# Expert stage: the routing chain in another order, and the two norms behind the stage by 128 rows inside its last step

### What does this kernel compute?

```python
h2 = modulate(rms_norm(x, norm_ffn_g), sh_ffn, sc_ffn).reshape(b * s, d)
y = moe_ffn(h2, w_router, b_router, w_e_gate, w_e_up, w_e_down, w_sh_gate, w_sh_up, w_sh_down)
return x + g_ffn * y.reshape(b, s, d)
...
def moe_ffn(h, ...):
    scores = sigmoid(h @ w_router)
    _, idx = top_k(scores + b_router, TOP_K)          # 8 of 64
    wts = take_along_axis(scores, idx, axis=-1)
    wts = wts / sum(wts, -1) * ROUTE_SCALE
    ...  # tokens sorted by expert into blocks of rows, swiglu of each block, added back by token
    return swiglu(h, w_sh_gate, w_sh_up, w_sh_down) + routed[:n]
...
first_block: return rms_norm(x, final_norm_g)
...
second_block: h = concatenate([meta, x], axis=1)
mixer_sublayer: hn = rmsnorm(h, g_mix); z = hn @ w_in
```

### What does the change do?

1. The store of x and the first weight fetches are issued inside the block of the norm, not in one of their own ahead of it.
2. In the routing chain, the eight groups of transposes that turn the activations back into rows (and the copies out of PSUM, now all on ScalarE and from `ps_d`) move from ahead of the router's scores to behind them, between the pieces of blocks 0 and 1. The low halves of the activations go to slots 3 and 4 of `w_hi` for blocks 0 to 3. The router's weights are rounded in the middle of the activations. The weights of the slots (`slot_weight`) are made in four pieces in and before the rounds, the low half of weight unit 2 comes later, and so do both `turn_hidden` and `down` of blocks 0 and 1.
3. The rows of gains, the meta tokens and x are loaded during the last blocks. The step that ends the stage now holds also the load of the expert rows in four parts, the residual and both norms, by 128 rows, with the multiply by the inverse root and by the final gain in one instruction. The blocks that did this are gone, and the second mixer begins with the turn of `xn_2`; its two tables are loaded beside that turn, whose jobs come in another order.

```diff
-    with nc.Block() as block:
...
+    def keep_and_fetch(sp):
+        sp.dma_start(scratch["x_kept"].rearrange("(t p) d -> p t d", p=P), x[:]).then_inc(x_kept.sem, 16)
+        for n in range(len(units)):
+            w, part = units[n]
+            row = 0 if w == 0 else 1 + order[w - 1][1]
+            if before(n) is None:
+                sp.dma_start(w_raw[:, slot(n), :], a["e_w"][row, part]).then_inc(w_in[slot(n)].sem, 16)
...
-                [(0, T, 0, lambda k: keep["gain_ffn"][:, k:k + 1], lambda k: keep["shift_ffn"][:, k:k + 1])])
+                [(0, T, 0, lambda k: keep["gain_ffn"][:, k:k + 1], lambda k: keep["shift_ffn"][:, k:k + 1])],
+                first=keep_and_fetch)
...
+    x_lo_all = w_hi[:, 3:5, :].rearrange("p s (k n) -> p (s k) n", n=S)
...
+    meta = core.sb("meta", [META, D], high=True)
+    stat = core.sb("rows_stat", [P, 4, 2 * T + 1])
+    rows = core.alias(h2, "token_rows", [P, T, D], F32)
+    gate_row, final_row = core.alias(lists, "gate_row", [P, D], F32), core.alias(pick, "final_g", [P, D], F32)
+    junk = core.alias(w_raw, "rows_junk", [P, D], F32)
+    xn = keep["xn_2"] = core.alias(w_hi, "xn_2", [P, T + 1, D], F32)
...
             sp.dma_start(wr[:], dram_rows(a["w_router"], 0, E)).then_inc(consts_in.sem, 16)
...
             sp.dma_start(rt[:], a["k_route"]).then_inc(consts_in.sem, 16)
-            sp.wait_ge(rows_out_act.sem, KD // 2)
-            sp.wait_ge(rows_out_dve.sem, KD // 2)
+            sp.wait_ge(rows_out.sem, KD)
             sp.dma_start(scratch["h2_rows"].rearrange("(t p) d -> p t d", p=P), h2r[:]).then_inc(rows_kept.sem, 16)
...
             sp.dma_start(scratch["slot_weights"].rearrange("(t p k) o -> p t (k o)", p=P, k=TOPK), wk[:]) \
...
                     unit_used(sp, before(n))
...
                         .then_inc(w_in[slot(n)].sem, 16)
+            sp.wait_ge(route_dve.sem, step["tables"])
+            sp.dma_start(gate_row[:], scratch["gate_rows"][1].partition_broadcast(P)).then_inc(gains_in.sem, 16)
+            sp.dma_start(final_row[:], a["final_norm_g"].partition_broadcast(P)).then_inc(gains_in.sem, 16)
+            sp.dma_start(meta[:], a["meta"]).then_inc(gains_in.sem, 16)
+            sp.wait_ge(x_turned.sem, NB - T)
+            sp.dma_start(x[:], scratch["x_kept"].rearrange("(t p) d -> p t d", p=P)).then_inc(x_back.sem, 16)
+            for s in range(NO):
+                sp.wait_ge(stored[s].sem, 16 * len(range(s, NB, NO)))
+            sp.wait_ge(out_done.sem, 2 * NB)
+            for t in range(T):
+                sp.dma_start(rows[:, t, :], scratch["expert_rows"][t * P:(t + 1) * P, :]).then_inc(part_in[t].sem, 16)
...
+            def rows_back(k):
+                if k == 0:
+                    act.wait_ge(x_kept.sem, 16)
+                act.wait_ge(rows_turned.sem, k + 1)
+                nc.scalar.activation(h2r[:, :, k * P:(k + 1) * P], ps_d[:, k % 2, :].rearrange("p (t d) -> p t d", t=T),
+                                     ACT.Copy).then_inc(rows_out.sem, 1)
             for k in range(KD):
+                if k == 4:
+                    act.wait_ge(consts_in.sem, 48)
+                    nc.scalar.activation(wr_hi[:], wr[:], ACT.Copy).then_inc(route_act.sem, 1)
                 nc.scalar.activation(x_hi[:, k, :], h2[:, k, :], ACT.Copy).then_inc(x_hi_done.sem, 1)
-                if k % 2:
-                    if k == 1:
-                        act.wait_ge(x_kept.sem, 16)
-                    act.wait_ge(rows_turned.sem, k + 1)
-                    nc.scalar.activation(h2r[:, :, k * P:(k + 1) * P], ps_x[:, S:2 * S].rearrange("p (t d) -> p t d", t=T),
-                                         ACT.Copy).then_inc(rows_out_act.sem, 1)
-            act.wait_ge(consts_in.sem, 48)
-            nc.scalar.activation(wr_hi[:], wr[:], ACT.Copy).then_inc(route_act.sem, 1)
             high(0)
...
             nc.scalar.activation(scT[:], ps_x[0:E, 0:S], ACT.Copy).then_inc(route_act.sem, 1)
...
             nc.scalar.activation(sc[:], ps_x[:, S:S + T * E].rearrange("p (t e) -> p t e", t=T), ACT.Sigmoid) \
...
             high(2)
+            rows_back(0)
+            rows_back(1)
             act.wait_ge(route_pe.sem, step["a_turned"])
...
             silu(0)
-            hidden_high(0)
+            for k in range(2, 6):
+                rows_back(k)
             silu(1)
+            rows_back(6)
+            rows_back(7)
             act.wait_ge(route_pe.sem, step["lists_mm"])
             nc.scalar.activation(lists[:, 0, :], ps_x[0:NR, 0:S], ACT.Copy).then_inc(route_act.sem, 1)
+            hidden_high(0)
             out(0)
...
             out(1)
...
                         high(n)
             out(NB - 1)
...
+            def square(i):
+                r = slice(0, META if i == META_AT else P)
+                if i == META_AT:
+                    act.wait_ge(gains_in.sem, 48)
+                    act.wait_ge(varied.sem, b_var + 1)
+                elif i < T:
+                    act.wait_ge(added.sem, i + 1)
+                else:
+                    act.wait_ge(finished.sem, i - T + 1)
+                act.wait_ge(squared.sem, b_sq + square_at[i])
+                nc.scalar.activation(junk[r, :], meta[:] if i == META_AT else x[:, i % T, :], ACT.Square,
+                                     accum_out=stat[r, 0, i:i + 1]).then_inc(squared.sem, 1)
+            def root(i):
+                act.wait_ge(varied.sem, b_var + var_at[i] + 2)
+                nc.scalar.activation(stat[:, 2, i:i + 1], stat[:, 1, i:i + 1], ACT.Sqrt).then_inc(rooted.sem, 1)
+            def scale(t):
+                i, r = (META_AT, slice(0, META)) if t == T else (T + t, slice(0, P))
+                act.wait_ge(inverted.sem, inv_at[i] + 1)
+                nc.scalar.activation(xn[r, t, :], meta[:] if t == T else x[:, t, :], ACT.Copy,
+                                     scale=stat[r, 3, i:i + 1])
+            square(META_AT)
+            square(0)
+            square(1)
+            root(0)
+            root(META_AT)
+            square(2)
...
+            square(T + 1)
+            root(T)
...
+            scale(2)
+            root(T + 3)
+            scale(3)
+            scale(T)
...
-            dve.wait_ge(x_kept.sem, 16)
             for k in range(KD):
-                dve.wait_ge(rows_turned.sem, k + 1)
-                if k % 2 == 0:
-                    nc.vector.tensor_copy(h2r[:, :, k * P:(k + 1) * P], ps_x[:, 0:S].rearrange("p (t d) -> p t d", t=T)) \
-                        .then_inc(rows_out_dve.sem, 1)
+                if k == 4:
+                    dve.wait_ge(route_act.sem, step["wr_hi"])
+                    nc.vector.tensor_tensor(wr_lo[:], wr[:], wr_hi[:].bitcast(F32), ALU.subtract).then_inc(route_dve.sem, 1)
                 dve.wait_ge(x_hi_done.sem, k + 1)
-                nc.vector.tensor_tensor(x_lo[:, k, :], h2[:, k, :], x_hi[:, k, :].bitcast(F32), ALU.subtract) \
+                nc.vector.tensor_tensor(x_lo_all[:, k, :], h2[:, k, :], x_hi[:, k, :].bitcast(F32), ALU.subtract) \
                     .then_inc(x_lo_done.sem, 1)
-            dve.wait_ge(route_act.sem, step["wr_hi"])
-            nc.vector.tensor_tensor(wr_lo[:], wr[:], wr_hi[:].bitcast(F32), ALU.subtract).then_inc(route_dve.sem, 1)
...
                 ins = nc.vector.scalar_tensor_tensor(sel[:, 1, t, :], sel[:, 0, t, :], ct[:, t:t + 1], mask[:, t, :],
...
             ins.then_inc(route_dve.sem, 1)
-            multiply(0)
             link(nc.vector.tensor_tensor(sc[:], sc[:], mask[:], ALU.mult))
...
             for t in range(T):
-                ins = nc.vector.tensor_scalar(sc[:, t, :], sc[:, t, :], total[:, 1, t:t + 1], 2.5, ALU.mult, ALU.mult)
-            link(ins)
+                nc.vector.tensor_scalar(sc[:, t, :], sc[:, t, :], total[:, 1, t:t + 1], 2.5, ALU.mult, ALU.mult)
             link(nc.vector.tensor_scalar(sel[:, 0], sel[:, 0], -1.0, None, ALU.add))
-            for t in range(T):
+            def slot_weight(t):
                 link(nc.vector.tensor_tensor(pick[:, 0], sel[:, 0, t, :].unsqueeze(1).to_broadcast([P, TOPK, E]),
...
                 ins = nc.vector.tensor_reduce(wk[:, t, :], pick[:, 1], AX, ALU.add)
-                if t < T - 1:
+                if t == T - 1:
+                    ins.then_inc(route_dve.sem, 1)
+                else:
                     link(ins)
-            ins.then_inc(route_dve.sem, 1)
...
             for s in range(1, 4):
...
             link(ins)
-            low(2)
-            hidden_low(0)
             dve.wait_ge(route_pe.sem, step["excl_mm"])
...
             link(nc.vector.tensor_scalar(excl[:, 0:3], off[0:E, :], excl[:, 3:4], None, ALU.add))
...
+            multiply(0)
+            low(2)
+            slot_weight(0)
             multiply(1)
+            slot_weight(1)
             dve.wait_ge(route_act.sem, step["lists"])
-            rounds(0, 2)
+            rounds(0, 1)
+            hidden_low(0)
+            rounds(1, 2)
             hidden_low(1)
-            rounds(2, 5)
```

(193 more changed lines are left out.)

27 lines of the change are left out of this document (removed).

### Where does the old version spend its time?

How to read it: one execution, slowest core, us unless ns; L and a number is a source line. 1 busy time by engine, 2 the same in 40 slices (tenths; PEclk the granted TensorE clock), 3 DMA queues, 4 the chain that set the end, 5 groups by cost and what they waited for, 6 DMA issues and landing times. The chain is left out here.

```text
span 4144.4 us, 47081 instructions
## 1 busy us (share of the span) xinstructions
PE 3796.9 (92%) x18652; PEld 3118.2 (75%) x18652; DVE 2441.3 (59%) x3754; ACT 1721.3 (42%) x1967; POOL 684.8 (17%) x390
## 2 busy tenths in 40 slices
PE   7998987679999999929969977999999999999999
PEld 5887866468787878828757666787888887888887
DVE  3463444678888888843457452898666634444444
ACT  3332422268888888832223232233333332222222
POOL 0002000067767767600000000000000000000000
PEclk9998778789999999969979688999999999999999
DMA  5352023267777787822112031344455455555554
GB/s 183 132 179 75 1 70 109 92 221 246 255 251 257 235 265 248 256 94 95 54 47 61 1 102 61 108 133 136 153 188 185 156 200 200 199 188 197 189 197 173
DMA packets 261386, 641.63 MB, mean 155 GB/s; under 512 B 49104, under 2 KB 162528, under 8 KB 218288
## 3 DMA queue, kind: packets, MB, share of 16 engines
q1 hardware_dynamic: 216800, 599.61, 41.3%
q0 software_dynamic: 44368, 39.01, 4.5%
HBM read 673.51 MB, written 125.33 MB: 193 GB/s over the span
## 5 line engine op out<-in xcount | busy, mean ns | idle before, releaser
L1643 DVE TENSOR_TENSOR w_lo<-w_raw,w_hi 128x2048 fp32r<-128x2048 f32 x288 | 653.0, 2290 | 124.0 <-ACT w_hi L1552 123.9
L1552 ACT ACTIVATE w_hi<-w_raw 128x2048 fp32r<-128x2048 f32 x288 | 543.8, 1918 | 67.6 <-DMA w_raw<-in_e_w,over_rows 60.6
L2552 DVE TENSOR_TENSOR w_lo<-w_raw,w_hi 128x2048 fp32r<-128x2048 f32 x128 | 293.2, 2291 | 353.2 <-ACT w_hi L2489 353.0
L2489 ACT ACTIVATE w_hi<-w_raw 128x2048 fp32r<-128x2048 f32 x128 | 245.3, 1916 | 528.4 <-DMA w_raw<-in_peer_u 282.7
L1267 PE MATMUL ps_peer<-peer_xT_hi,w_hi 128*128 128x512 f32 x1024 | 408.9, 399 | 4.5 <-DVE w_lo L2552 4.5
L1267 PE MATMUL ps_peer<-w_hi,coef_hi 128*128 128x512 f32 x1024 | 399.2, 390 | 3.6 <-DVE coef_lo L2649 3.6
L1269 PE MATMUL ps_peer<-peer_xT_hi,w_lo 128*128 128x512 f32 x1024 | 399.9, 391 | 0.0
L1268 PE MATMUL ps_peer<-peer_xT_lo,w_hi 128*128 128x512 f32 x1024 | 399.6, 390 | 0.0
L1268 PE MATMUL ps_peer<-w_lo,coef_hi 128*128 128x512 f32 x1024 | 399.1, 390 | 0.0
L1269 PE MATMUL ps_peer<-w_hi,coef_lo 128*128 128x512 f32 x1024 | 398.9, 390 | 0.0
L1783 PE MATMUL ps_gu<-w_hi,h2T_hi 128*128 128x512 f32 x792 | 322.0, 407 | 0.7 <-DVE w_lo L1643 0.7
(11 more groups left out here) (491 smaller groups left out, 7664.6 us busy)
## 6 DMA issues: line engine op xcount, KB each, us to landing
w_raw<-in_e_w SPq DMA_DIRECT2D x195, 1024.0 KB, 7.0
w_raw<-in_peer_u SPq DMA_DIRECT2D x64, 1024.0 KB, 5.9
w_raw<-in_peer_v SPq DMA_DIRECT2D x64, 1024.0 KB, 4.9
acts<-act_out SPq DMA_DIRECT2D x64, 512.0 KB, 6.6
gates<-gate_tile SPq DMA_DIRECT2D x8, 4096.0 KB, 15.2
act_back<-acts SPq DMA_DIRECT2D x64, 512.0 KB, 5.8
gates_back<-gates SPq DMA_DIRECT2D x64, 512.0 KB, 7.0
w<-in_w_in SPq DMA_DIRECT2D x60, 512.0 KB, 4.8
```

The source lines that it names most:

```text
L1552: nc.scalar.activation(w_hi[:, slot(n), :], w_raw[:, slot(n), :], ACT.Copy).then_inc(hi_done.sem, 1)
L1643: nc.vector.tensor_tensor(w_lo[:, slot(n), :], w_raw[:, slot(n), :], w_hi[:, slot(n), :].bitcast(F32), ALU.subtract).then_inc(lo_done.sem, 1)
L2489: nc.scalar.activation(w_hi[:, n % 2, :], w[:, n % 2, :], ACT.Copy).then_inc(w_hi_done.sem, 1)
L2552: nc.vector.tensor_tensor(w_lo[:, n % 2, :], w[:, n % 2, :], w_hi[:, n % 2, :].bitcast(F32), ALU.subtract) \
```

### How fast was the old version?

| | |
|---|---|
| median of 3 runs | 4114.55 us (4109.36 to 4134.33) |
| profiled execution, own time | 4146.18 us |
| its span | 4144.4 us |
| PE / PEld busy | 3796.9 us (92%) / 3118.2 us (75%) |
| DVE / ACT / POOL busy | 2441.3 us (59%) / 1721.3 us (42%) / 684.8 us (17%) |
| mean granted TensorE clock | 0.938 |

### What did the forecast say?

PE was taken as busy 92% of the span, with the change acting in two stretches where it isn't: 4114.5 - 17.5 (front) - 20.5 (end) = 4076.5 us. Predicted 4077 us, range 4064 to 4098.

### What happened to the run time?

The kernel now needs 1.3% less time.

| | before | after |
|---|---|---|
| median of 5 runs | 4115.11 us (4109.36 to 4143.07) | 4077.75 us (4065.48 to 4091.72) |
| ratio | | 0.9874, 95% interval 0.9835 to 0.9912 |
| profiled execution, span | 4146.18 us, 4144.4 us | 4067.6 us, 4065.4 us |
| granted TensorE clock over the span | 0.938 | 0.95 |

The kernel is faster by 1.26% by the ratio. The medians alone are 0.91% apart; the runs of one kernel spread by 25 us and more, so the stage is better read from stretches of the traces than from whole times. The two spans lie 79 us apart: 22.6 us of that were there before the change acts at all (the last residual add of the first mixer ended at 710.32 us before and 687.71 after, in code that is the same), and about 7.6 more came behind the last mark of the table.

A forecast was written before the change was run, and what follows sets the result against it.

The forecast's parts named there:

- the end: Serial end of the stage: the turn's first evacuation 20.5 us earlier, by earlier landing of rows and one pipeline without four barriers.
- the front: Routing chain that the first gathered block waits for: last table at about 816 us instead of 833.75, 17.5 us earlier.
- near 25 us: End of the stage: length of the one pipeline of multiplies, adds, squares and scalings by 128 rows, without four barriers.
- The 7 us for the loads: End of the stage: the first 128 rows land about 7 us earlier, as gains and x are there.
- its 4 us: Ahead of the router's scores: of 7.4 us idle memset time and the copies moved away, only about 4 us reach them.
- Given back: Routing rounds: two slot-weight pieces (4 us) sit inside them, and blocks 2 and 3 still pace them.
- The other side: The 91 or so steady blocks: if each is half a microsecond worse, 47 us come back and the time is 4123 us.

The follow-up runs named there:

- the routing front alone: The whole change with its third part undone, against the kernel before: median 4103.92 us of 13 runs, ratio 0.9956.

### Why the time came out where it did

**The main cause.** The stage became 48.8 us shorter, of 4115, in two serial stretches, while the 95 gathered blocks between them kept their pace (920.9 us before, 921.8 after). The larger part is the end: with it alone the kernel took 0.9938 of the time (0.9913 to 0.9964), and the way from the last hidden values to the next projection shrank by 29.2 us, from 93.9 to 64.8. With the routing front alone it took 0.9956 (0.9932 to 0.9981), and the last routing table came 20.7 us earlier. The intervals of these two ratios overlap, the distances don't depend on them. Each half works without the other. At the end 6.0 us came from a program block that is no longer closed behind GpSimd's last scatter, 6.3 from loads that are already there or come by 128 rows (the two weren't separated), 15.0 from one pipeline in place of steps over all rows with barriers between them, and 2.9 in the turn and the start of the projection; 1.1 us were lost ahead of the last scatter.

**What the prediction had.** It gave 4077 us, within 1%, as the likeliest case, from 17.5 us of the front and 20.5 of the end. The median was 4077.75, inside the range of 4064 to 4098, but the ratio was 0.9874: faster by 1.26%, beyond the 1% that was taken as likeliest (a gain of over 1% had the chance 0.34). By the ratio the 4114.55 us of before become 4063, just below the range. The two stretches were the right ones, and both terms of the sum were too small: 38 us were forecast and 48.8 measured inside the stage. That the median met the forecast so closely is luck, as the runs of one kernel spread over 25 us.

**The end, 20.5 us forecast, 29.1 measured: the term that failed most.** The 20.5 were meant up to the first evacuation of the turn (the turn is the transposes ahead of the next projection, an evacuation the copy of their result out of PSUM), where 26.2 were measured (69.25 to 43.01 us behind the last hidden values); 2.9 more came behind it. The pipeline of 128 rows was sized well: from the first multiply to the first evacuation of the turn "near 25 us" and 25.04 measured (39.99 before). The wait ahead of it was not. The prediction took 7 us, for rows that land sooner as gains and x are already there; 11.3 were measured. (Its own pieces, 7 us there and 40 less 25 behind, make 22 us, and it took 20.5 without saying why.) The 7 us for the loads were near: from the first load to the first multiply 9.62 us became 3.29. What it gave no price is the closing of the program block ahead of the first load. From the last scatter's start to the first load it took 12.17 us before and 6.15 after, although the scatters land in 5.9 us. With the block closed behind the last scatter and all else as changed, the distance was 12.28 us again. Closing this block behind GpSimd's scatters thus costs 6.1 us, and 5.69 of them are GpSimd's DRAIN at the block's end, where the norm block in front of the stage now follows its predecessor within 0.35 us. The clue was in the profile before: the last scatter at 1788.08 us, 5.9 us to land, and a first load only at 1800.25.

The other miss at the end is the turn itself, for which no term stood. Before, nearly all of it ran at 1.2 GHz, and after, its second half at 2.4; granted clock per stretch, before and after (us, busy of PE, PEld, DVE, ACT, POOL, PEclk, DMA share, GB/s):

```profile
1852.00:1856.00 4.00, 4.00 (x17) 2.68 (x15) 2.25 (x3) 0.82 (x3) 0.00 (x0) 0.50 0.00 0
1856.00:1860.00 4.00, 2.80 (x12) 1.92 (x11) 2.25 (x3) 1.09 (x4) 0.00 (x0) 0.68 0.00 0
```

```profile
1783.00:1785.00 2.00, 2.00 (x13) 1.59 (x11) 0.99 (x2) 0.63 (x3) 0.00 (x0) 0.65 0.00 0
1785.00:1787.00 2.00, 1.96 (x16) 1.46 (x14) 1.25 (x3) 1.09 (x4) 0.00 (x0) 1.00 0.00 0
```

The first evacuation was at 1849.86 us before and at 1781.31 after, so the clock rose between 6 and 10 us behind it before and between 2 and 4 after. VectorE's eight evacuations began over 8.8 us before and over 6.1 after. The same turn in the kernel with the block closed, with a granted clock of 0.50 until the last of them, took 7.7. So the new order of the jobs is worth 1.1 us, and the rise of the clock inside the turn 1.6. The second is not a fixed gain: in three more kernels with the new end, whose pipeline took the same 25.04 us, the eight evacuations began over 5.9, 6.6 and 6.9 us.

**The front, 17.5 us forecast, 21.5 measured.** That only 4 of the 7 us of early issue would reach the router's weights was right to a tenth: their low half came at 32.26 us behind the last residual add before and at 28.26 after, since the loads of the router's weights and tables now wait behind the 9.4 MB of earlier transfers, of which 6.3 had moved when the first of them was issued; the 256 KB of the router's weights took 2.7 us from issue to landing before and 9.4 after. The Trainium skill's page "DMA: Bandwidth & Descriptors", in "Queues, rings and completion order", says that each DMA engine takes the descriptors of a ring in order; these two times agree. But with nothing changed except that the store of x and the first weight fetches are issued inside the norm's block, the last table came 7.0 us earlier, not 4: the scores then ran at a higher granted clock (0.87 against 0.75 over 13.8 us, six matmuls at the lower level against thirteen), which was worth 1.4 of the 3 us; the other 1.6 weren't isolated. Of the order of the chain, the slot weights were the largest piece that was measured: with these twelve instructions put back ahead of the ranks the last table came 7.6 us later, though the rounds were then free of two of the four pieces. The rest, 21.5 less 7.0 and 7.6, about 7 us, is what was left out of the chain beside them (the wait for block 0's product, one low half of 2.3 us, the `down` of block 0), by subtraction and not by a run. The moved transposes gave nothing: with all eight groups ahead of the scores again the last table came at 102.2 us against 101.9, because ScalarE stands waiting for the tables there anyway (2.20 us even with the eight copies ahead of it). The prediction had counted these copies together with the early issue in its 4 us; they are no part of it, as the early issue alone brought the router's weights to 28.2 us too. In the order of the chain the 4.0 us that were missed are 1.5 up to the end of the scores, where the clock was, 0.6 from there to the first max of the lists (15.6 us saved, 15 forecast), and 1.9 in the rounds.

**Given back.** The prediction took off 1.5 us for slot weights inside the rounds (the 16 rounds of max and replace that sort the lists), and in sum nothing was given back: from the first max to the last table it took 42.8 us before and 42.4 after. The pieces do cost about 2 us there, as with all of them ahead of the ranks the same stretch took 40.4 us. But the rounds had room, as VectorE waits in them for the blocks of the shared expert. These waits on the timeline of DVE, for blocks 2 and 3 before the change:

```profile
806.23 0.42 DVE L1650 TENSOR_TENSOR hidden<-silu_gate,ps_gu 128x256 f32<-128x256 f32 x1 [7.39 <-issue]
...
820.64 0.42 DVE L1650 TENSOR_TENSOR hidden<-silu_gate,ps_gu 128x256 f32<-128x256 f32 x1 [7.75 <-issue]
```

and for blocks 1 and 3 after it:

```profile
754.88 0.42 DVE L1753 TENSOR_TENSOR hidden_lo<-ps_h,hidden_hi 128x256 fp32r<-128x256 f32 x1 [4.31 <-ACT hidden_hi L1607]
...
779.91 0.42 DVE L1748 TENSOR_TENSOR hidden<-silu_gate,ps_gu 128x256 f32<-128x256 f32 x1 [5.88 <-issue]
```

The two waits were 15.1 us together before and 10.2 after, while the two pieces of slot weights that lie between them take 4.3.

**The other side.** The forecast slowdown, half a microsecond more in each gathered block by another phase of fetches, did not come: 0.9 us more in all of them, and 1.7 less with the front alone. Only the single run with the block closed had them slower, by 7.6 us in all.

### What carries over to other kernels?

Read the end of a stage from the last store's issue, its landing and the next engine's first instruction: what lies between landing and issue is the boundary itself, and behind GpSimd's scatters it was 6 us where it is 0.35 at the norm in front of the stage. Before work is moved off a chain, look for what the chain will wait for next: eight groups of transposes moved behind the scores saved nothing, as the tables' load was last, while twelve small VectorE instructions moved off were worth 7.6 us. TensorE's clock can also rise at another moment of a short stretch: here that was 1.4 us in the scores and 1.6 in the turn, and among kernels with the same turn the time of its evacuations differed by up to 1.8 us. That belongs in the range.

### What did the runs show of the hardware that was not expected?

- Closing a program block in which GpSimd had scattered until its end took 12.17, 12.28, 12.23 and 12.14 us (the kernel before, the whole change with the block closed, the front alone, the early fetches alone) from the start of the last scatter to the next block's first issue, against 6.08 to 6.15 us where SyncE waited for the same scatters inside the block. In all eight kernels GpSimd's DRAIN at the end of that block took 5.69 us and began only once the last scatter had landed. At the other block ends of the kernel before it took 0.19 us at most, but for one of 21.95 us, in which GpSimd's own arithmetic still ran. Why it takes 5.69 us behind scatters that have landed isn't shown.
- In the scores, all on the same shapes, thirteen matmuls of 0.63 to 0.66 us came before those of 0.39 us in the kernel before, and six in the kernel with the fetches alone. In the kernel before:

```profile
744.26 0.63 PE L1785 MATMUL ps_x<-h2T_hi,w_router_lo 128*64 128x512 f32 x1
744.68 0.63 PE L1783 MATMUL ps_x<-h2T_hi,w_router_hi 128*64 128x512 f32 x1
...
750.22 0.39 PE L1783 MATMUL ps_x<-h2T_hi,w_router_hi 128*64 128x512 f32 x1
750.44 0.39 PE L1784 MATMUL ps_x<-h2T_lo,w_router_hi 128*64 128x512 f32 x1
```

In these rows they start 0.42 and 0.22 us apart; over nearly all of the scores it is 0.427 and 0.225 to 0.232 us. The Trainium skill's page "TensorE: Matmul & The Clock Gate", in "Wait — 56ns, not 53.3ns?", gives 426.7 and 215.7 ns between starts of matmuls of 512 columns at the two levels of the clock; the trace agrees with the first, and at the higher level it shows about 0.23 us, some 5% more than the page.
- Ahead of the stage, in code that the change leaves alone, the profiled executions came to its start at 686.3, 687.7, 703.9, 706.3, 710.3, 712.2 and 712.4 us, and one at 770.8. A difference of whole times below 1% needs many runs, or the distances inside the stage.
